# Row transposes by DMA instead of TensorE in a gMLP and attention encoder

**Profiler page.** The page is one execution under the profiler, slowest core; times in us unless marked ns, Lnnn a source line. Parts: engine busy times, 40 slices in busy tenths (PEclk is TensorE's granted clock), DMA queues, the critical chain, the costliest instruction groups (busy, mean ns, idle before and its releaser), DMA issues.

```text
span 2934.4 us, 54588 instructions; the slowest of 8 cores (2927.6 to 2934.4 us)
## 1 busy us (share of the span) xinstructions
PE 2849.6 (97%) x18248; PEld 1516.5 (52%) x18248; DVE 1793.9 (61%) x2615; ACT 1443.6 (49%) x2084; POOL 889.5 (30%) x1965
## 2 busy tenths in 40 slices
PE   6999989999999999998999999989999999999998
PEld 4566644444444444445677666754444444444444
DVE  1554457657658558563656666655685675775764
ACT  4344445536436336352566556654463464553643
POOL 2221123324224224233222223223343332333422
PEclk9999999999999999999999999988999999999999
DMA  9788573121221221475122221277512122122111
GB/s 179 172 180 195 172 163 78 70 86 37 80 82 32 82 58 51 114 159 115 45 88 88 82 87 58 81 141 144 116 62 94 36 74 86 30 87 83 33 58 44
DMA packets 178674, 272.96 MB, mean 93 GB/s; under 512 B 70624, under 2 KB 116960, under 8 KB 178272
## 3 DMA queue, kind: packets, MB, share of 16 engines
q1 hardware_dynamic: 116160, 219.92, 22.9%
q0 software_dynamic: 62240, 49.55, 12.5%
HBM read 237.19 MB, written 67.11 MB: 104 GB/s over the span
## 4 chain that ended last, share of the span: by engine, by line
PE 94%; DMA 2%; DVE 2%; issue 1%; POOL 1%; ACT 1%; DVEq 0%; POOLq 0%; ACTq 0%; SPq 0%
PE ps L796 41%; PE ps L810 21%; PE ps L1253 8%; PE ps L1261 7%; PE ps L444 4%; PE ps L433 4%; PE ps L469 3%; PE ps L1288 3%; PE ps L1314 2%; PE ps L97 1%; DMA big<-hin 1%; DMA hmid<-big 1%; PE ps L458 0%; DVE big L1436 0%; ACT big L1370 0%
## 5 line engine op out<-in xcount | busy, mean ns | idle before, releaser
L796 PE MATMUL ps<-big 128*128 128x512 bf16 x5632 | 1221.7, 380 | 6.6 <-DVE big L596 4.3
L796 PEld LDWEIGHTS ps<-big 128*128 128x128 bf16 x5632 | 551.4, 98 | 673.9 <-issue 11.9
L844 ACT ACTIVATE big<-ps,big 128x512 f32<-128x512 f32 x704 | 540.8, 774 | 614.0 <-PE ps L796 587.6
L810 PE MATMUL ps<-big 128*128 128x512 bf16 x2816 | 610.6, 379 | 0.0
L902 DVE SCALAR_TENSOR_TENSOR big<-ps,big 128x512 f32<-128x512 f32 x704 | 525.8, 747 | 110.3 <-ACT big L844 100.9
L905 DVE SCALAR_TENSOR_TENSOR big<-ps,big 128x512 f32<-128x512 f32 x704 | 528.4, 751 | 73.7 <-DVE big L902 0.5
L992 POOL TENSOR_TENSOR big<-big 128x512 bf16<-128x512 f32 x352 | 384.5, 1092 | 427.0 <-ACT big L854 426.4
L810 PEld LDWEIGHTS ps<-big 128*128 128x128 bf16 x2816 | 275.5, 98 | 332.0
L1370 ACT ACTIVATE big<-ps 128x512 bf16<-128x512 f32 (+2 forms) x368 | 275.6, 822 | 222.5 <-PE ps L1288 222.5
L142 ACT ACTIVATE big<-big 128x1024 bf16<-128x1024 f32 x192 | 202.3, 1054 | 299.8 <-DVE big L913 262.4
L913 DVE TENSOR_TENSOR big<-ps,big 128x1024 f32<-128x1024 f32 x64 | 78.4, 1224 | 423.7 <-PE ps L810 336.0
(11 more groups left out here) (70 smaller groups left out, 2080.9 us busy)
## 6 DMA issues: line engine op xcount, KB each, us to landing
big<-hmid SPq DMA_DIRECT2D x192, 512.0 KB, 5.1
hmid<-big SPq DMA_DIRECT2D x96, 512.0 KB, 3.1
big<-hin SPq DMA_DIRECT2D x64, 512.0 KB, 7.1
big<-f_w_in POOLq DMA_DIRECT2D x43, 512.0 KB, 15.3
hout<-big SPq DMA_DIRECT2D x32, 512.0 KB, 2.6
big<-f_w_down POOLq DMA_DIRECT2D x22, 512.0 KB, 39.5
big<-a_w_in POOLq DMA_DIRECT2D x4, 1024.0 KB, 22.8
big<-w_kv POOLq DMA_DIRECT2D x4, 1024.0 KB, 13.5
```

Source lines behind the costliest of these rows:

```text
L796: ins = e.matmul(self.core.bank(2 * u + half), lhsT=self.up_weight(j, half, k), rhs=self.hnT[:, k, :], start=(k == 0), stop=(k == 7))
L810: ins = e.matmul(self.core.bank(2 * u + half), lhsT=self.gated[:, k, b * 128:(b + 1) * 128], rhs=self.Wd[:, k, half * 512:(half + 1) * 512 ...
L844: e.activation(out=self.acc[n % 3][:, half, 0:512], in_=self.up_bank(t, j, half), func=AF.Identity, scale=self.cw[:, f, 2:3], bias=self.cw ...
```

**Old kernel.**

- time, median of 3 runs: 2963.5 us
- the profiled execution: its time, its span: 2935.96 us, 2934.4 us
- TensorE (PE) busy: 2849.6 us, 97%
- VectorE (DVE), ScalarE (ACT), GpSimd (POOL) busy: 61%, 49%, 30%
- chain that ended last, share of TensorE: 94%
- DMA transposes: 56, median 3.2 us from issue to landing
- gMLP, 60 to 420 us: PE busy 343.38 us, DVE 182.93, DMA share 0.72
- start, 0 to 30 us: PE busy 12.35 us, DMA share 0.98
- attention, 1440 to 2000 us: PE busy 533.61 us, DVE 330.81, ACT 327.58, POOL 152.59, DMA share 0.30

**Task.**

```python
def reference(x, ...):                       # DEPTH = 2: layer 0 is mixer A, layer 1 mixer B
    h = x
    for l in range(DEPTH):
        if l < N_A_LAYERS:
            h = h + gmlp_mixer(rmsnorm(h, a_norm_g[l]), ...)
        else:
            if l == N_A_LAYERS:
                kv = rmsnorm(h, kv_norm_g) @ w_kv
                k_shared, v_shared = jnp.split(kv, 2, axis=-1)
            h = h + chunk_attention(rmsnorm(h, b_norm_g[j]), k_shared, v_shared, b_w_q[j], b_rel_bias[j], b_w_o[j])
        h = h + conv_ffn(rmsnorm(h, f_norm_g[l]), f_w_in[l], f_conv_w[l], f_conv_b[l], f_w_down[l])
    return rmsnorm(h, final_norm_g)

def gmlp_mixer(h, w_in, v_norm_g, w_s, b_s, w_out):
    u, v = jnp.split(jax.nn.gelu(h @ w_in), 2, axis=-1)
    v = rmsnorm(v, v_norm_g)                 # then per block of 128 rows and group of 128 columns:
    s = jnp.einsum('gij,bnjgc->bnigc', w, v) + b_s.T[None, None, :, :, None]
    return (u * s) @ w_out
```

**Modification.** Every transpose of rows and of attention outputs becomes a DMA transpose from SBUF to SBUF, issued by SyncE; only the one of the small spatial weights stays on TensorE. VectorE multiplies by the gain in place, in the attention for K/V and for Q (GpSimd no longer does). `raw` and the transposes' turns in PSUM go. In the gMLP the loads of the next stage's weights are issued two tiles later, and behind the attention three instead of two first steps of F1 are put between its last pairs.

```diff
-    def pe_transposes(self, e, src, bank):
-        for k in range(8):
-            ins = e.transpose(out=self.psb[:, bank * 1024 + k * 128: bank * 1024 + (k + 1) * 128],
-                              in_=src[:, k * 128:(k + 1) * 128], identity=self.ident)
-    def dve_gain_copy(self, e, out, bank, gain):
-        return e.tensor_tensor(out=out, in0=self.bank_bf(bank), in1=gain.unsqueeze(2).to_broadcast([128, 8, 128]),
+    def dve_gain(self, e, out, src, gain):
+        return e.tensor_tensor(out=out, in0=src, in1=gain.unsqueeze(2).to_broadcast([128, 8, 128]), op=ALU.mult)
...
 class Rows:
-    BY_TRANSFER = ((36, 64), (100, 128))
     def sp_transpose(self, e, m, out):
         e.wait_ge(self.s_xn, m + 1)
-        e.dma_start_transpose(out=out, in_=self.xn[m % 4]).then_inc(self.s_Tx[m % 4], 16)
+        e.dma_start_transpose(out=out, in_=self.xn[m % 4]).then_inc(self.s_T[m % 4], 16)
...
 class PhaseA:   # pe
-            if self.t_in(t) is not None:
-                self.rows.pe_pair(e, self.ring, self.t_in(t))
             self.pe_O(e, t, 0)
...
     def dve_hnT(self, e, t):
         for b in range(2):
+            block = self.hnT_block(t, b)
             e.wait_ge(*self.rows.transposed(2 * t + b))
-            self.core.dve_gain_copy(e, self.hnT_of(t)[:, :, b * 128:(b + 1) * 128], 2 * u + b,
-                                    self.core.g_a).then_inc(self.rows.s_hnT, 1)
+            self.core.dve_gain(e, block, block, self.core.g_a).then_inc(self.rows.s_hnT, 1)
...
         for t in range(self.NTL):     # pool
-            if 1 <= t <= 11:
+            if 3 <= t <= 13:
...
     def sp(self, e, f0):
-        for m in range(2, 6):
-            rows.sp_norm(e, m)
+        for m in range(4):
+            rows.sp_transpose(e, m, self.hnT_block(m // 2, m % 2))
+            rows.sp_norm(e, m + 2)
...
+            if self.t_in(t) is not None:
+                self.sp_transposes(e, self.t_in(t), f0)
             for b in range(2):
                 e.wait_ge(self.s_h, 2 * t + b + 1)
                 rows.sp_store(e, 2 * t + b)
+    def sp_transposes(self, e, t, f0):
+        e.wait_ge(self.s_V, 2 * (t - 2) + 2 if t < self.NTL else 2 * self.NTL)
...
 class PhaseB:
-    SPARE = {2: ("T", 0), 3: ("OT", 0), 4: ("T", 1), 5: ("OT", 1)}
-    UP_IN_TAIL = 2
+    GAINS_AT = {2: 0, 3: 1}
+    UP_IN_TAIL = 3
...
                 if 8 * t + p >= 1:
                     self.pe_pv(e, 8 * t + p - 1, (self.s_exp, self.score[t, p, 0] + 1))
-                if self.spare(t, p) is not None:
-                    self.pe_spare(e, *self.spare(t, p), (self.s_exp, self.score[t, p, 0] + 1))
                 self.pe_work(e, self.BESIDE[p, 1], t)
...
                     self.dve_normalize(e, 8 * t + p - 1)
-                if self.spare(t, p) is not None:
-                    self.dve_spare(e, *self.spare(t, p), f1)
                 self.dve_mul(e, t, p, 2)
                 self.dve_work(e, self.BESIDE[p, 1], t)
+                if p in self.GAINS_AT:
+                    self.dve_rows_ahead(e, t + 2, self.GAINS_AT[p], f1)
...
+    def dve_hnT(self, e, tt, q):
+        raw = self.hnT_block(tt, q)
+        e.wait_ge(*self.rows.transposed(self.BASE + 2 * tt + q))
+        self.core.dve_gain(e, self.hnT_q[tt % 2][:, :, q * 128:(q + 1) * 128], raw, self.core.g_q).then_inc(
+            self.rows.s_hnT, 1)
+        e.wait_ge(self.rows.s_hnT, self.BASE + 2 * tt + q + 1)
+        self.core.dve_gain(e, raw, raw, self.core.g_kv).then_inc(self.s_hkv, 1)
...
-    def pool_hnT(self, e, tt, q):
...
         for t in range(self.NTL):     # sp
             m = self.BASE + 2 * t
+            self.sp_rows_ahead(e, t + 2, f1)
...
             if t >= 1:
+                self.sp_OT(e, t - 1)
                 self.sp_stores(e, t - 1)
...
+    def sp_OT(self, e, t):
+        e.wait_ge(self.s_O, 8 * (t + 1))
+        if t >= 1:
+            e.wait_ge(self.s_wo, 4 * t)
+        for q in range(2):
+            e.dma_start_transpose(out=self.OT[:, :, q * 128:(q + 1) * 128],
+                                  in_=self.O_sb[t % 2][:, q, :]).then_inc(self.s_OT[q], 16)
```

More of the change, by code:

```diff
@@ L174, in __init__ @@
         self.s_xn = core.sem("xn")
-        self.s_T = core.sem("transposed")
-        self.s_Tx = core.sems("transposed_by_transfer", 4)
+        self.s_T = core.sems("transposed", 4)
         self.s_hnT = core.sem("hnT")
     def transposed(self, m):
[L181 to L184, removed]
+        return self.s_T[m % 4], 16 * (m // 4 + 1)
     def rows(self, m):
@@ L223, in act_pair @@
         self.act_scale(e, 2 * pair + 1)
[L225 to L232, removed]
 class Ring:
@@ L316, in __init__ @@
         self.count_U(1, 1)
-        self.count_T(2)
         self.count_U(2, 0)
@@ L340, in count_S @@
         self.ring.use(self.s_prod, 2 * t + 2, "S", t, 1)
-    def count_T(self, t):
-        self.ring.use(self.rows.s_hnT, 2 * t + 2, "T", t)
     def count_U(self, t, s):
@@ L388, in pe @@
         e.wait_ge(self.core.s_ident, 3)
-        self.rows.pe_pair(e, self.ring, 0)
         self.pe_U(e, 0, 0)
-        self.rows.pe_pair(e, self.ring, 1)
         self.pe_U(e, 1, 0)
@@ L394, in pe @@
         self.pe_U(e, 1, 1)
-        self.rows.pe_pair(e, self.ring, 2)
         self.pe_U(e, 2, 0)
@@ L543, in dve @@
             if t + 2 >= self.NTL:
-                for b in range(2):
-                    f0.dve_hnT(e, 0, 2 * (t + 2 - self.NTL) + b, 2 * self.ring.unit("T", t + 2) + b,
-                               (self.s_V, 2 * self.NTL))
+                f0.dve_gain(e, 0, 2 * (t + 2 - self.NTL))
+                f0.dve_gain(e, 0, 2 * (t + 2 - self.NTL) + 1)
             self.dve_residual(e, t, 0)
@@ L556, in dve_features, with hnT_block @@
         self.dve_prod(e, t, 1)
+    def hnT_block(self, t, b):
+        return self.hnT_of(t)[:, :, b * 128:(b + 1) * 128]
     def dve_hnT(self, e, t):
-        u = self.ring.unit("T", t)
-        if t >= 3:
-            e.wait_ge(self.s_V, 2 * (t - 2) + 2)
         for b in range(2):
+            block = self.hnT_block(t, b)
             e.wait_ge(*self.rows.transposed(2 * t + b))
-            self.core.dve_gain_copy(e, self.hnT_of(t)[:, :, b * 128:(b + 1) * 128], 2 * u + b,
-                                    self.core.g_a).then_inc(self.rows.s_hnT, 1)
+            self.core.dve_gain(e, block, block, self.core.g_a).then_inc(self.rows.s_hnT, 1)
     def dve_vn(self, e, t, b):
@@ L621, in pool @@
         for t in range(self.NTL):
-            if 1 <= t <= 11:
-                if t == 7:
+            if 3 <= t <= 13:
+                if t == 9:
                     e.wait_ge(self.s_prod, 2 * 5)
-                if t == 11:
+                if t == 13:
                     e.wait_ge(self.s_wsT_pe, 1)
                     e.wait_ge(self.core.s_ident, 3)
-                f0.pool_win(e, 2 * t - 2)
-                f0.pool_win(e, 2 * t - 1)
+                f0.pool_win(e, 2 * t - 6)
+                f0.pool_win(e, 2 * t - 5)
             if self.t_in(t) is not None:
@@ L645, in pool, with sp @@
             f0.pool_wd(e, q)
-    def sp(self, e):
+    def sp(self, e, f0):
         rows, w = self.rows, self.w
@@ L657, in sp @@
                     in_=w["a_b_s"][0].partition_broadcast(128)).then_inc(self.s_row, 16)
-        rows.sp_norm(e, 6)
-        rows.sp_norm(e, 7)
+        for m in range(4, 6):
+            rows.sp_transpose(e, m, self.hnT_block(m // 2, m % 2))
+            rows.sp_norm(e, m + 2)
         self.core.sp_params(e, w)
@@ L669, in sp @@
                 rows.sp_store(e, 2 * t + b)
+    def sp_transposes(self, e, t, f0):
+        e.wait_ge(self.s_V, 2 * (t - 2) + 2 if t < self.NTL else 2 * self.NTL)
+        for b in range(2):
+            self.rows.sp_transpose(e, 2 * t + b, self.hnT_block(t, b) if t < self.NTL else
+                                   f0.hnT_block(2 * (t - self.NTL) + b))
 class PhaseF:
@@ L740, in count @@
                 ring.use(self.s_res, 4 * t + b + 1, self.l, "D", t, b)
[L741 to L749, removed]
     def up_weight(self, j, half, k):
@@ L784, in pe @@
                 self.pe_down(e, t, b)
-                if self.pair_ahead(t, b) is not None:
-                    self.rows.pe_pair(e, self.ring, self.pair_ahead(t, b))
     def pe_up(self, e, t, j):
@@ L869, in dve @@
                 elif b == 0 and not self.final:
-                    u = self.ring.unit("T", self.pair_ahead(t, b))
-                    attention.dve_hnT(e, 0, 2 * u, (self.s_up, 44 * self.NTL))
-                    attention.dve_hnT(e, 1, 2 * u + 1, (self.s_up, 44 * self.NTL))
+                    attention.dve_hnT(e, 0, 0)
+                    attention.dve_hnT(e, 0, 1)
                 if self.final and b >= 1:
@@ L876, in dve @@
             self.dve_final(e, self.NTL - 1, 3)
[L878 to L882, removed]
     def hnT_block(self, b):
@@ L890, in dve_gain @@
         e.wait_ge(*self.rows.transposed(self.base + 4 * t + b))
-        e.tensor_tensor(out=block, in0=block, in1=self.gain.unsqueeze(2).to_broadcast([128, 8, 128]),
```

(121 more changed lines are left out.)

11 lines of the change are left out of this document (removed).

**Outcome.** The edit cost 1.9% of the run time.

The medians are 3011.26 us for the changed kernel and 2963.2 us for the one before. Without them the changed kernel takes 3000.68 to 3018.55 us, 3008.8 us on average, against 2953.9 us: a ratio of 1.0186, 95% interval [1.0106, 1.0266]. It is slower; whether by more than 2% the interval leaves open.

What follows compares the result with a forecast made beforehand. TensorE was taken to set the pace in the gMLP and attention: 21.0 + 36.9 + 14.4 us saved, 10 + 10 given back, about 3 us saved between stages, some 55 us less: 2908 us, 2885 to 2945 at 8 in 10.

Steps and rivals of the forecast that it cites:

- the attention: Attention stage: 36.9 us of transposes and 14.4 us of waits for the spare PSUM bank go; 10 us of new stalls allowed.
- the start: Start of the gMLP: transposes slow beside weight loads delay the first projection; 10 us more allowed until the pipeline is full.
- VectorE's budget: Attention: VectorE gives up 64 copies of 680 ns, takes 64 gains of about 1216 ns, some 34 us more; it has room.
- has most of a tile's time to land: gMLP: the transfer, about 3.2 us when the queues are quiet, has most of a tile's time to land.
- The saving on TensorE: gMLP: 288 transposes go, saving 21.0 us of TensorE.
- one term between stages: Between stages: about 3 us saved.
- The rival that came near: gMLP: transposes queue behind weight loads, 18 pairs each hold VectorE and TensorE some 7 us, 126 us; slower by over 2%: 0.08.

**Why the prediction was wrong: the attention gained as forecast, the gMLP lost 124 us.**

The forecast was 2908 us, 55 us below the 2963.5 us measured before; measured were 3000.68 to 3018.55 us, on average 1.9% more than the kernel before (2953.9 us). (The rows it was worked from are of an execution of 2935.96 us, and 55 us off that would be 2881 us.) Between the profiled executions lie 82.6 us: on the slowest core of each the gMLP takes 124 us longer (532.0 us to the channel mixer's first matmul against 408.3), the attention 38 us less (652.0 against 690.4), the two channel mixers together 3 us less.

**The main cause.** In the gMLP the transposes land too late and TensorE waits: at the start for the first projections, at the end for the channel mixer, and in between for the scaling of v, which VectorE does behind the gains. There are two reasons that each weigh about half, and both had to be undone to show it. (1) At the start and the end the transposes share the DMA engines with weight loads: a transpose that takes 3.3 us in the quiet channel mixer took 22.30 us on the chain of the start and 26.19 us ahead of the channel mixer. With the loads held until the transposes had landed, the first V projection came at 69.1 instead of 99.2 us and the gap ahead of the channel mixer fell from 31.3 to 3.5 us. (2) In between they are issued too late: SyncE issues in order, and the transposes stood behind residual row loads that wait until the last tile's store has landed (10.25 us in one round). With the transposes moved ahead of those loads and nothing else, TensorE's waits for the scaling of v fell from 35.9 to 1.7 us and the middle of the gMLP, from the first V projection to the last output projection, from 401.5 to 343.1 us. To the channel mixer's first matmul it took 532.0 us after the change, 463.6 with the loads held alone, 468.2 with the order alone and 416.1 with both, against 408.3 before. With both edits the kernel took 2904.7 us, a ratio of 0.9893 to the kernel before; with the gMLP's transposes back on TensorE and the attention's by transfer, 2904.13 us, 0.9887.

**Right: the attention.** The prediction took 36.9 us of transposes and 14.4 us of waits for a PSUM bank off, gave 10 us back for VectorE's gains, and so had 41 us; measured were 38 us. The sum fits better than its terms. Its rows begin at 1440 us, but the stage begins at 1328 us and has 41.8 us of transposes. Of the 38 us, 28.8 are TensorE's busy time (after 3.5 us more of F1's first steps, which moved into the stage) and 9.6 its idle time:

```profile
1328.30:2018.70 690.40, 652.42 (x7217) 455.26 (x7215) 391.41 (x882) 374.65 (x528) 186.86 (x335) 0.97 0.32 88
```

```profile
1448.20:2100.20 652.00, 623.61 (x6705) 424.73 (x6703) 384.19 (x880) 374.56 (x528) 77.66 (x275) 0.97 0.55 120
```

These are the whole stage before and after: its window, its length, and the busy time of TensorE's matmuls, its weight loads, VectorE, ScalarE and GpSimd. Some new stalls came: 11.7 us of scores waiting for the normalisation, against 4.1 us before. But VectorE's budget came out by another road (the last section): its busy time in the stage fell from 391.41 to 384.19 us instead of rising by 34.

**Wrong: "has most of a tile's time to land".** This is the step that failed: the prediction put the gMLP's waits for transposes at nothing, apart from the start. It costed them by the 3.2 us of a quiet queue and counted their slack from when their rows are ready. The page before already showed a DMA share of 0.72 in that stage, and in the code of the change SyncE issues them behind the tile's residual loads. It asked how long the transfer takes, not when it is issued. In the middle the median landing was 8.9 us, and it did no harm once issued earlier (9.8 us then). The saving on TensorE was there: with the order mended the middle took 14 us less than before the change, and TensorE was busy in it for 331.06 us on core 7, against 343.61.

**Wrong in size: the start.** It was priced at 10 us and cost 48. The prediction read a row load that hung for 9.04 us behind weights, and said that a transpose would be slow there too. It missed that the transposes are links in a chain: the issue itself held SyncE for 11.01 us, the next row load behind it landed after 17.94, the last transpose of that tile after 22.30. It also took that load for the first projection's; that one began at 15.1 us before, and the wait was the second tile's. Holding the loads gives 30 of the 48 us back; 18 us stayed with both edits, with single steps of 7.00 (issue), 7.30 (row load) and 5.83 us (transpose) still on the chain while the first weights load. That this remainder would go with TensorE doing the first tiles alone wasn't run.

**Missed: the end.** The next stage's first tile is transposed into the buffer that the gMLP's last tile still reads, so it can't start early, and the down weights are loaded at that moment. The prediction's one term between stages was 3 us saved; this border cost 31 us. Before, the transposes waited in PSUM and only the gain was left.

**The rival that came near.** The prediction's own way to a slower kernel was that transposes queue behind weight loads all through the gMLP and hold VectorE and TensorE, 126 us against the gain. The 126 us were close to the 124 us of the slowest core, but that is in part luck: core by core the loss was 79 to 125 us, and the mechanism was half of it. In the middle it was SyncE's order.

**Open.** The loss in the middle differs from core to core, 4 to 44 us, and so does the clock. On the slowest core (7) TensorE had a granted clock of 0.80 from 380 to 480 us, where it was busy for 97.33 us, on core 6 too 0.80, on core 2 0.95; in the 260 us before, with the waits, core 7 had 0.93, against 1.00 in the same stretch before the change. On core 7, 32 matmuls took 6.92 us ahead of that and 8.40 us in it:

```profile
182.27 6.92 PE ps L407 x32
392.34 8.40 PE ps L407 x32
```

By these two rows the low clock cost about 16 us of the 90 us from 390 to 480 us, in which TensorE was busy throughout (an estimate); core 2 lost 30 us in the middle and not 44. 0.80 lies between the two levels of 1.2 and 2.4 GHz; why these cores got it wasn't tried.

**What to carry to other kernels.**

Before a transpose moves from an engine to a transfer, ask when the issuing queue comes to it, what that queue waits for ahead of it, and what else is on the DMA engines then; the landing time of a quiet stage says little about a stage that loads weights. In this kernel a slow transfer did no harm where it was issued a store earlier (9.8 us in the middle), and held TensorE at stage borders, where nothing else was ready. Moving the attention's transposes, whose bank the scores waited for, together with the gains on GpSimd that held up VectorE, gained 38 us; moving the gMLP's, which merely took TensorE's time, gained nothing net even with both edits (2904.7 against 2904.13 us). That this holds for other kernels isn't shown.

**What the runs showed of the hardware.**

**A slow issue.** Issuing a transpose holds SyncE, and longer beside other transfers. Two took 7.32 us to issue in the gMLP after the change (DMA share 0.85 from 160 to 260 us), four took 5.28 us between tiles of the channel mixer (0.27), and one took 11.01 us at the start (0.99). What holds the engine isn't shown.

```profile
209.23 7.32 SPq L191 DMA_TRANSPOSE big<-big  x2
```

```profile
612.83 5.28 SPq L191 DMA_TRANSPOSE big<-big  x4
```

The Trainium skill ("DMA: Bandwidth & Descriptors", Queues, rings and completion order) says that each DMA engine takes turns between the queues that have work for it, packet by packet. The trace agrees as far as it goes: the transposes issued in the first 60 us after the change, beside the weight loads, took a median of 19.1 us, and 3.3 us in the channel mixer. No view here shows the turns themselves.

**GpSimd's gains had slowed VectorE.** In the attention VectorE's multiplications of 128x512 by the bias took 762 ns on average before and 425 ns after, 97.5 us against 54.4, though they are the same instructions (before, then after):

```profile
L1457 DVE TENSOR_TENSOR big<-big 128x512 bf16<-128x512 bf16 x128 | 97.5, 762 | 144.0 <-ACT big L1370 144.0
```

```profile
L1373 DVE TENSOR_TENSOR big<-big 128x512 bf16<-128x512 bf16 x128 | 54.4, 425 | 80.3 <-ACT big L1289 80.3
```

Before, 101 of the 128 took 0.42 or 0.43 us and 27 took 0.56 to 2.60 us. All 27 began while GpSimd was at a pair of gains, and 22 of them ended 0.27 to 0.29 us after that pair. One of them (VectorE and GpSimd of the kernel before, around 1497 us):

```profile
1497.65 2.60 DVE L1457 TENSOR_TENSOR big<-big 128x512 bf16<-128x512 bf16 x1 [0.81 <-ACT big L1370]
```

```profile
1496.22 3.74 POOL L1540 TENSOR_TENSOR big<-big 128x1024 bf16<-128x1024 bf16 x2
```

The slow one ends 0.29 us after GpSimd's two gains do. The change took those gains off GpSimd, and with them 43 us of VectorE's busy time; with the 42 us of copies out of PSUM that also went, they pay for the 78.2 us of gains it took over. After the change no such multiplication takes over 426 ns. The Trainium skill ("SBUF — State Buffer", SBUF: two separate sides) says that VectorE and GpSimd share a pair of SBUF ports that one of them locks for a whole instruction, a VectorE instruction with two SBUF inputs among them. The pair of rows agrees, and shows more: VectorE's instruction came in GpSimd's first gain and waited out the second as well.
